# Summing all late modulation tiles in the heads, with two tile buffers in borrowed map columns

## The diff under test

All 128 turns are placed before the values stage: heads 1 to 4 hold 13 turns at their events, heads 5 and 6 hold 10, and each own chunk of heads 1 to 7 holds one. For the first 88 turns the tiles rotate over four buffers. The two new ones are the columns of heads 4 to 7 in tiles 0 to 3 of the maps `hgf` and `daf`, which no head has written yet; ScalarE waits for turn 88 before it writes a map of head 4. After that the two old buffers are used. A tile in a borrowed buffer is written as 4 pieces of 256 floats (1 KB) in each partition. The three chunk buffers that lie in the place of the tile buffers and of the condition's row now hold output chunks 0 to 2, loaded in steps 1 to 3 of the values stage.

```diff
--- before.py
+++ after.py
@@ -109,24 +109,43 @@
 ADA_TURNS = 128
 
 
-ADA_FIRST = (6, 7, 7, 8, 10, 11)
-ADA_HEAD = (0, 1, 2, 3, 4, 5, 6, 7, 8, 10, 11)
-ADA_OWN = (2, 3, 4, 5)
+ADA_FIRST = (6, 7, 7, 10, 11, 11)
+ADA_EARLIER = (0, 1, 2, 2, 3, 4, 5, 6, 7, 7, 10, 11, 11)
+ADA_LATER = (0, 1, 2, 3, 4, 5, 6, 7, 10, 11)
 ADA_LAST = (0, 1, 2, 3, 4, 5, 7, 8)
-ADA_STEPS = {m: 1 + m % 2 for m in range(KT, 2 * KT)}
+LENT = 4
 
 
 def ada_turns(h, e):
 
-    return (ADA_FIRST if h == 0 else ADA_LAST if h == HEADS - 1 else ADA_HEAD).count(e)
+    return (ADA_FIRST if h == 0 else ADA_LAST if h == HEADS - 1 else ADA_EARLIER if h <= LENT else ADA_LATER).count(e)
 
 
 def ada_own(h, i):
 
-    return int(h > 1 and i in ADA_OWN)
-
-
-assert sum(ada_turns(h, e) for h in range(HEADS) for e in range(EVENTS)) + sum(ada_own(h, i) for h in range(HEADS) for i in range(OWN_CHUNKS)) + sum(ADA_STEPS.values()) == ADA_TURNS
+    return int(h > 0)
+
+
+ADA_LENT = sum(ada_turns(h, e) for h in range(LENT + 1) for e in range(EVENTS)) + sum(ada_own(h, i) for h in range(LENT + 2) for i in range(OWN_CHUNKS))
+assert ADA_LENT % 4 == 0
+
+
+def ada_buffer(t):
+
+    return t % 4 if t < ADA_LENT else (t - ADA_LENT) % 2
+
+
+def ada_next_in(t):
+
+    return next((n for n in range(t + 1, ADA_TURNS) if ada_buffer(n) == ada_buffer(t)), None)
+
+
+def ada_turn_in(t):
+
+    return sum(ada_buffer(n) == ada_buffer(t) for n in range(t + 1))
+
+
+assert sum(ada_turns(h, e) for h in range(HEADS) for e in range(EVENTS)) + sum(ada_own(h, i) for h in range(HEADS) for i in range(OWN_CHUNKS)) == ADA_TURNS
 
 X_MOD, X_HI, X_LO = 4, (6, 8, 10, 12), (7, 9, 11, 13)
 
@@ -246,6 +265,8 @@
     dam = sb("dam", [P, NT_TILES, HO], f32r)
     daf = nc.alloc_sbuf_tensor_at("daf", [P, NT_TILES, HO], f32, offset=da_place)
     kf, ee = lf, g1
+    lent = slice(HO - 4 * OWN, HO)
+    ada_tiles = [b.rearrange("p (t n) -> p t n", t=4) for b in adab] + [m[:, 0:4, lent] for m in (hgf, daf)]
 
 
     cur[0] = start_place
@@ -317,22 +338,22 @@
     assert cur[0] <= chain_end
 
 
-    cur[0] = x_place + 4 * slab_bytes
-    IN_SLABS = 12 * slab_bytes // (4 * CW)
-    rawb = [sb(f"rawb{i}", [P, CW]) for i in range(IN_SLABS)]
-    cur[0] = x_place + 2 * slab_bytes
-    IN_LATE = 2 * slab_bytes // (4 * CW)
-    rawb += [sb(f"rawb{i}", [P, CW]) for i in range(IN_SLABS, IN_SLABS + IN_LATE)]
-    rawb += raw
     cur[0] = work
     IN_ADA = 3
-    rawb += [sb(f"rawb{i}", [P, CW]) for i in range(len(rawb), len(rawb) + IN_ADA)]
+    rawb = [sb(f"rawb{i}", [P, CW]) for i in range(IN_ADA)]
+    cur[0] = x_place + 4 * slab_bytes
+    IN_SLABS = IN_ADA + 12 * slab_bytes // (4 * CW)
+    rawb += [sb(f"rawb{i}", [P, CW]) for i in range(IN_ADA, IN_SLABS)]
+    cur[0] = x_place + 2 * slab_bytes
+    IN_LATE = IN_SLABS + 2 * slab_bytes // (4 * CW)
+    rawb += [sb(f"rawb{i}", [P, CW]) for i in range(IN_SLABS, IN_LATE)]
+    rawb += raw
     RAW_B = len(rawb)
 
     def rawb_after(i):
 
         if i < IN_SLABS:
-            return (4 * CW * (i + 1) - 1) // slab_bytes + 1
+            return (4 * CW * (i - IN_ADA + 1) - 1) // slab_bytes + 1
         return 14
 
     def slab(m):
@@ -356,7 +377,7 @@
     qb = ps("qb", 512)
 
     S = {n: nc.alloc_semaphore(n) for n in (
-        "hi_ready", "lo_ready", "chunk_used", "main_free0", "main_free1", "ada_loaded0", "ada_loaded1",
+        "hi_ready", "lo_ready", "chunk_used", "main_free0", "main_free1", "ada_loaded0", "ada_loaded1", "ada_loaded2", "ada_loaded3",
         "ada_summed", "row_ready", "cols_ready", "lam_loaded", "diag_ready", "silrow_full", "silrow_ready",
         "silc_hi", "silc_split", "ada0_hi", "ada0_lo", "cols_taken", "t_full", "t_free",
         "s_full", "qk_ready", "nmax_ready", "ee_ready", "d_ready", "gsig_ready",
@@ -551,14 +572,15 @@
 
             def ada_load(t):
 
-                sp.dma_start(adab[t % 2][:, :], wada_late[t]).then_inc(S[f"ada_loaded{t % 2}"], 16)
+                b = ada_buffer(t)
+                sp.dma_start(ada_tiles[b], wada_late[t].rearrange("p (t n) -> p t n", t=4)).then_inc(S[f"ada_loaded{b}"], 16)
 
             def ada_next():
 
                 t = next(turns)
-                if t + 2 < ADA_TURNS:
+                if ada_next_in(t) is not None:
                     sp.wait_ge(S["ada_summed"], t + 1)
-                    ada_load(t + 2)
+                    ada_load(ada_next_in(t))
 
             sp.wait_ge(S["silrow_full"], 1)
             for t in range(2):
@@ -570,6 +592,11 @@
                         load(m + RAW_A)
                 kind, h, c = ORDER[n]
                 if kind == "own":
+                    if (h, c) == (1, 0):
+                        sp.wait_ge(S["lo_ready"], EARLY + IN_PLACE)
+                        sp.wait_ge(S["rows_stored"], 64)
+                        for t in (2, 3):
+                            ada_load(t)
                     if ada_own(h, c):
                         ada_next()
                     continue
@@ -621,20 +648,19 @@
                 if m + 4 < 14:
                     slab_load(m + 4)
                 values_load(m + 2)
+                if 1 <= m <= IN_ADA:
+                    sp.wait_ge(S["ada_summed"], ADA_TURNS)
+                    load(OUT0 + m - 1)
             for m in range(KT):
                 if m + 2 < KT:
                     values_load(KT + m + 2)
-                for _ in range(ADA_STEPS[KT + m]):
-                    ada_next()
-                for i in range(IN_SLABS + IN_LATE):
+                for i in range(IN_ADA, IN_LATE):
                     if rawb_after(i) == m + 1:
                         sp.wait_ge(S["y_full"], KT + m + 1)
                         load(OUT0 + i)
-            for n in range(OUT0 + IN_SLABS + IN_LATE, N_CHUNKS):
-                if n < OUT0 + RAW_B - IN_ADA:
-                    sp.wait_ge(S["lo_ready"], OUT0 - RAW_A + n - OUT0 - IN_SLABS - IN_LATE + 1)
-                elif n < OUT0 + RAW_B:
-                    sp.wait_ge(S["ada_summed"], ADA_TURNS)
+            for n in range(OUT0 + IN_LATE, N_CHUNKS):
+                if n < OUT0 + RAW_B:
+                    sp.wait_ge(S["lo_ready"], OUT0 - RAW_A + n - OUT0 - IN_LATE + 1)
                 else:
                     sp.wait_ge(S["lo_ready"], n - RAW_B + 1)
                 load(n)
@@ -1118,6 +1144,8 @@
                 act.wait_ge(S["t_full"], use + 1)
                 if use == t_mix(0):
                     act.wait_ge(S["rows_stored"], 64)
+                if h == LENT:
+                    act.wait_ge(S["ada_summed"], ADA_LENT)
                 act.activation(dst[:, :, OWN * h:OWN * (h + 1)], tb[:, 0:NT_TILES * OWN].rearrange("p (t n) -> p t n", n=OWN), ACT.Copy).then_inc(S["t_free"], 1)
 
             def softmax(h):
@@ -1637,12 +1665,12 @@
             def ada_sum():
 
                 t = next(turns)
-                b = t % 2
+                b, half = ada_buffer(t), t % 2
                 if t == 0:
                     dve.wait_ge(S["silrow_ready"], 1)
-                dve.wait_ge(S[f"ada_loaded{b}"], 16 * (t // 2 + 1))
-                dve.tensor_tensor_reduce(adab[b][:, :], adab[b][:, :], silrow[:, b * 1024:(b + 1) * 1024], 1.0, 0.0, ALU.mult, ALU.add,
-                                         madd[:, t:t + 1]).then_inc(S["ada_summed"], 1)
+                dve.wait_ge(S[f"ada_loaded{b}"], 16 * ada_turn_in(t))
+                dve.tensor_tensor_reduce(ada_tiles[b], ada_tiles[b], silrow[:, half * 1024:(half + 1) * 1024].rearrange("p (t n) -> p t n", t=4),
+                                         1.0, 0.0, ALU.mult, ALU.add, madd[:, t:t + 1]).then_inc(S["ada_summed"], 1)
 
             for n in range(STARTED, A_CHUNKS):
                 for m in splits(n):
@@ -1711,11 +1739,7 @@
                     slab_modulate(m + 2)
                 if m == DA_STEP:
                     values_taken(0)
-                if m in ADA_STEPS:
-                    ada_sum()
                 gathered_low(m)
-                if ADA_STEPS.get(m) == 2:
-                    ada_sum()
                 if m == 0:
                     run(last, 0)
                 if m == 1:
```

## What the kernel has to compute

```python
def adaln(cond, w, b):
    m = jax.nn.silu(cond) @ w + b
    return m.reshape(m.shape[0], N_ADA, D_MODEL)

def finish_layer(h, mixed, gt1, sh2, sc2, gt2, w_out, ln1_g, ln1_b, w_ff1, w_ff2, ln2_g, ln2_b):
    y = mixed @ w_out
    h = layer_norm(ALPHA * h + gt1 * y, ln1_g, ln1_b)
    u = modulate(h, sh2, sc2)
    ff = jnp.square(jax.nn.relu(u @ w_ff1)) @ w_ff2
    return layer_norm(ALPHA * h + gt2 * ff, ln2_g, ln2_b)

def reference(...):
    # D_MODEL 2048, SEQ 512, CTX_LEN 256, 8 + 8 heads of 128, D_FF 8192, all float32
    sh1, sc1, gt1, sh2, sc2, gt2 = [m[:, j, None, :] for j in range(6)]      # m = adaln(c, ...)
    csh1, csc1, ... = ...                                                    # of adaln(c_ctx, ...)
    qd, kd, vd, qh, zf, zb, ih, gh = split_projection(modulate(h, sh1, sc1) @ w_in)
    ... = split_projection(modulate(hc, csh1, csc1) @ w_in)
    o_da = da_output(diff_attend(rope(qd), [rope(kd), kd_c], [vd, vd_c], lam), da_norm_w, lam_init)
    o_f, o_b = hgrn2_chunk_scan forwards and backwards, each from the state after the context
    o_hg = hg_output(o_f + flip(o_b), gh, hg_norm_w)
    return finish_layer(x, concatenate([o_da, o_hg]), gt1, sh2, sc2, gt2, ...)
```

## The kernel as it stood

| what | value |
|---|---|
| time, median of 3 runs | 1323.44 us (1317.6 to 1334.89) |
| the profiled execution, its own time | 1317.43 us |
| its span, slowest core (core 7) | 1315.6 us |
| spans of all cores | 1301.3 to 1315.6 us |
| TensorE busy | 1104.4 us (84%) |
| VectorE busy | 1029.1 us (78%) |
| ScalarE busy | 673.3 us (51%) |
| data moved by DMA | 338.82 MB, mean 258 GB/s |

### Profiler output for the unedited kernel

The page is one execution under the profiler, slowest core; times in us unless marked ns, Lnnn a source line. Parts: engine busy times, 40 slices in busy tenths (PEclk is TensorE's granted clock), DMA queues, the critical chain, the costliest instruction groups (busy, mean ns, idle before and its releaser), DMA issues.

```text
span 1315.6 us, 14982 instructions; the slowest of 8 cores (1301.3 to 1315.6 us)
## 1 busy us (share of the span) xinstructions
PE 1104.4 (84%) x5262; PEld 844.8 (64%) x5262; DVE 1029.1 (78%) x1393; ACT 673.3 (51%) x840; POOL 73.1 (6%) x70
## 2 busy tenths in 40 slices
PE   3777889999999999999788988774798987787674
PEld 1222578888888888877677866652655665555553
DVE  4787658787888888776898775598899998787775
ACT  3776534434353443524444422373787876676671
POOL 0233400000000000000050000001000000000000
PEclk8988989999999999999899999797999989898896
DMA  9899755888788787855545789987899999999990
GB/s 276 288 339 334 226 156 172 263 240 256 238 233 253 249 258 250 255 166 173 148 144 130 211 267 320 309 267 255 265 336 333 328 334 339 329 329 337 334 336 27
DMA packets 91753, 338.82 MB, mean 258 GB/s; under 512 B 10512, under 2 KB 10976, under 8 KB 87584
## 3 DMA queue, kind: packets, MB, share of 16 engines
q1 hardware_dynamic: 88560, 329.64, 78.7%
q10 hardware_dynamic: 2720, 6.85, 1.6%
q0 software_dynamic: 400, 1.38, 0.3%
HBM read 337.27 MB, written 0.56 MB: 257 GB/s over the span
## 4 chain that ended last, share of the span: by engine, by line
DVE 29%; DMA 29%; PE 25%; issue 6%; ACT 5%; DVEq 4%; SPq 1%; POOL 0%; ACTq 0%; POOLq 0%
DVE w L1320 15%; PE acc L743 14%; DMA rawb<-wstream 12%; DMA adab<-wada_late 7%; ACT w L1020 4%; DMA raw<-wstream 3%; DVE adab L1644 3%; PE sc L882 3%; DMA xst<-xc 3%; DMA lamv<-small 2%; PE acc L942 1%; DMA raw<-wown 1%; PE qb L761 1%; PE tb L800 1%; DVEq L1575 1%
## 5 line engine op out<-in xcount | busy, mean ns | idle before, releaser
L743 PE MATMUL acc<-x,w 128*128 128x512 f32 (+1 forms) x1920 | 371.4, 352 | 13.4 <-DVE w L1320 8.6
L1320 DVE TENSOR_TENSOR w<-rawb,w 128x1024 fp32r<-128x1024 f32 x266 | 312.8, 1220 | 52.7 <-ACT w L1020 51.3
L743 PEld LDWEIGHTS acc<-x,w 128*128 128x128 f32 x1920 | 308.3, 190 | 63.6 <-issue 13.4
L1020 ACT ACTIVATE w<-rawb 128x1024 fp32r<-128x1024 f32 x266 | 269.4, 1052 | 53.7 <-DMA rawb<-wstream 41.9
L1020 ACT ACTIVATE w<-raw 128x1024 fp32r<-128x1024 f32 (+1 forms) x146 | 152.7, 1051 | 221.3 <-DMA raw<-wown 77.7
L1320 DVE TENSOR_TENSOR w<-raw,w 128x1024 fp32r<-128x1024 f32 (+1 forms) x146 | 176.2, 1215 | 66.7 <-ACT w L1020 66.4
L1644 DVE CUSTOM_DVE_ANT_0 adab<-adab,silrow 128x1024 f32<-128x1024 f32 x128 | 155.9, 1218 | 45.2 <-DMA adab<-wada_late 44.8
L942 PE MATMUL acc<-w,fhl 128*128 128x512 f32 x512 | 146.5, 434 | 27.0 <-DVE w L1320 23.6
L987 PE MATMUL sc<-w,uhl 128*128 128x512 f32 x512 | 143.7, 423 | 24.9 <-DVE uhl L1817 9.9
L942 PEld LDWEIGHTS acc<-w,fhl 128*128 128x128 f32 x512 | 100.5, 207 | 66.3 <-ACT w L1020 27.4
L987 PEld LDWEIGHTS sc<-w,uhl 128*128 128x128 f32 x512 | 96.3, 201 | 71.6 <-issue 30.6
(11 more groups left out here) (238 smaller groups left out, 1065.4 us busy)
## 6 DMA issues: line engine op xcount, KB each, us to landing
rawb<-wstream SPq DMA_DIRECT2D x266, 512.0 KB, 18.4
adab<-wada_late SPq DMA_DIRECT2D x128, 512.0 KB, 5.1
raw<-wstream SPq DMA_DIRECT2D x101, 512.0 KB, 5.7
adar<-wada_early SPq DMA_DIRECT2D x32, 1024.0 KB, 9.4
raw<-wown SPq DMA_DIRECT2D x41, 512.0 KB, 4.9
xst<-xc ACTq DMA_DIRECT2D x16, 384.0 KB, 9.5
xkf<-xt SPq DMA_DIRECT2D x14, 384.0 KB, 5.0
mrow<-rows SPq DMA_DIRECT2D x16, 256.0 KB, 4.5
```

The costliest lines, as they stand in the source:

```text
L743: ins = pe.matmul(bank[:, lo:hi], w2[slot_of(n)][:, w, kk * P:(kk + 1) * P], x2[:, CK * j + kk, lo // OWN:hi // OWN, x, :], start=j == 0 a ...
L1020: act.activation(whi(slot)[:, 0:width(n)], buf[:, 0:width(n)], ACT.Copy).then_inc(S["hi_ready"], 1)
L1320: tt(wlo(slot)[:, 0:w], raw_of(n)[0][:, 0:w], w2[slot].bitcast(f32)[:, 0, 0:w], ALU.subtract).then_inc(S["lo_ready"], 1)
```

## Forecast, written ahead of the run

It took TensorE to bound the heads and late tiles the values stage's second half; 17 us saved there minus 5 us more waiting in the heads gave 12 us less: 1311 us, range 1294 to 1325.

## Timing with the edit

Slower: a run takes 0.76% more time than it did.

| | before | after |
|---|---|---|
| median of runs | 1325.04 us (11 runs) | 1334.52 us (11 runs) |
| profiled execution, its own time | 1317.43 us | 1334.52 us |
| span of its slowest core | 1315.6 us | 1332.7 us |

The ratio of after to before is 1.0076, with a 95% interval of 1.0047 to 1.0105: the change makes the kernel about 10 us slower. 1311 us were predicted.

The account below looks back on a forecast made before the run.

Parts of the forecast that it names:

- the gain in the values stage: Second half of the values stage: sixteen steps without late tiles take 89 instead of 106 us, 17 us saved.
- the feed-forward stage would only start earlier or later: Feed-forward stage: bound by DMA (1.00 share, 334 GB/s), buffers full at its start, so its end moves with its start.
- the cost of the added turns: Heads: TensorE's wait for the low parts of weights, 8.6 us, grows by some 5 us.
- VectorE busy for 91% instead of 83% of the time: Heads 1 to 4: added turns cost some 5 us of VectorE in about 57 us, from 83% to about 91% busy.
- 285 GB/s of its DMA estimate: Heads 1 to 4: the added turns take the DMA from 257 to some 285 GB/s.
- the borrowed buffers: Map columns: writing pieces of 1 KB may make those loads a little longer; the four buffers hide it.
- The named rival: Heads 1 to 4: turns waiting for tiles hold up weight splitting; 5 us lost in each of five heads, about 1331 us.

## Review

### Why the prediction was wrong

**The outcome.** 12 us less were predicted (1311 us), and the kernel became 10 us slower (ratio 1.0076, interval 1.0047 to 1.0105), outside the range of 1294 to 1325 us. The main cause is that the eight heads grew from 466.5 to 494.9 us: TensorE takes its work in a fixed order, and the added late tiles, with their sums on VectorE and their loads, delay results that TensorE waits for. (A head is six stripes of weights, each with two places, called events, where VectorE takes other work; a turn is the sum of one late tile.) The single largest place is the mixing, a short product late in stripe 2 that needs the matrix `dmat` of VectorE: 13.3 of the 25.6 us lost in heads 1 to 6 lie in the stretch from stripe 2 to stripe 3 that holds it. With the same 128 turns placed so that none more than before stood ahead of the mixing, this loss was 0.0 us.

**Right: the gain in the values stage.** The prediction said that without the 24 late tiles a step is bound by TensorE at 5.1 us, and that 17 us would be saved. The chain of waits after shows 4.15 + 0.95 us for each step and no late tile; the stage is 15.1 us shorter, and the output weights and the norm 2.5 us more. That the feed-forward stage would only start earlier or later is borne out roughly: it runs at a DMA share of 1.00 in both kernels, but took 391.2 us before and 396.5 after in the one profiled execution of each.

**Wrong: the cost of the added turns, "I expect this to grow by some 5 us."** The prediction took as the whole cost of the added turns in the heads that TensorE's wait for the low parts of weights, 8.6 us, would grow by 5 us, with VectorE busy for 91% instead of 83% of the time. This is the step that failed: the heads grew by 28.4 us. The wait that it named came out near: it grew by 6.4 us, from 7.8 to 14.2 us (medians of the cores). (The 285 GB/s of its DMA estimate is a slip: four more tiles of 0.52 MB in 57 us on top of 257 GB/s give about 294. Measured on core 7 were 84% and 258 GB/s from 400 to 500 us, as the heads got longer instead.) Two terms were put at nothing.

First, a wait that reads zero before has a slack, and the slack was not looked up. The matrix for the mixing was ready a median 1.4 us before TensorE took it. The change put turns at the first two chunks of the next head's weights (own chunks 0 and 1) and, in heads 1 to 4, a second turn at event 2 ahead of it, 1.2 us each, and on top of them waits for their tiles. TensorE then waited 10.1 us for it (median of the cores), where it had waited 0. The Trainium skill says in "PSUM — Partial Sum Buffer", section Engine vs sequencer instructions, that VectorE's queue is strictly first in, first out, and that matmuls keep program order. The trace agrees: `dmat`, 0.31 us long, starts at 372.76 on core 0 behind two sums, a weight split between them and a short reciprocal, and TensorE, idle for 1.54 us, has stripe 3 behind it. In head 5, just after the switch back to two buffers, the chain of waits on core 0 runs through two tiles before the mixing (start us, us, what):

```profile
485.59 5.33 DMA adab<-wada_late
...
490.94 1.22 DVE adab L1672
...
492.20 4.74 DMA adab<-wada_late
...
496.96 1.23 DVE adab L1672
...
498.35 0.33 DVE dmat L1498
...
498.71 2.28 PE tb L813 x12
```

Second, the clock. In the heads the time in which TensorE neither multiplied nor loaded weights rose from 15.2 to 33.8 us (medians of the cores), and its time at half the clock, granted 0.5, which is 1.2 instead of 2.4 GHz, rose from 8.4 to 23.9 us. While at half clock it was busy for 7.7 us before and for 22.0 us after; if the added 14.3 us would have taken half as long at the full clock, some 7.1 us are lost, an estimate. The two together, 18.6 + 7.1 = 25.7 us, are most of the 28.4 us. Of the 18.6 us of idle time, 10.1 are the wait for the mixing and 6.4 that for the low parts of weights. The Trainium skill, "TensorE: Matmul & The Clock Gate", section What's actually happening, has the clock depend on how busy the engine has been of late; the rows agree in direction, as the granted clock of one core from 400 to 500 us went from 1.00 to 0.97 while its busy time went from 98.7 to 95.0 us.

**The other half: weights.** Some 12 of the 25.6 us lie at the other stripes. In the program only two buffers hold raw chunks, and one is loaded again when its low part is taken, so both a late tile's load and a sum ahead of the low part can make the next chunk late. Of the 24 added turns, 22 were cut in two ways. With their tiles nearly not loaded but all sums done, TensorE's wait for the low parts fell from 14.2 to 6.8 us (7.8 before the change) and the loss at stripe 4 from 4.5 us to -1.1. With all tiles loaded but the 22 sums cut to 8 of 1024 columns, the wait stayed at about 14.7 us. But with both cut it was 11.5 us, and the stripes outside the mixing lost 11.3 us, nearly the 12.3 of the changed kernel. So the loads have a part in this half, and how much of it is theirs stays open: a longer stop at the mixing may give VectorE time to get ahead with the weights behind it, so that the waits do not add up one by one. That is argued, not tried. In the kernel with these turns cut on both sides, one turn in each of heads 0 to 4 put back from the end of the head (event 11) to event 8, as before, took 5.0 us off the loss, 4.4 of them at stripes 0 and 1. Moving work within the head does not free it: with the turns behind the mixing 13.3 us came back there and, on balance, 9 us were lost at the other stripes.

**Not the cause: the borrowed buffers.** The kernel before with the four buffers alone took 0.9993 of the time (0.9965 to 1.0022) with heads of 466.6 us; 32 tiles went through the borrowed map columns there, against 44 in the change. The changed kernel without the two borrowed buffers had heads of 514.0 us, 19 us longer than with them.

**The named rival.** The prediction gave 1331 us as the strongest way to end slower, by turns that wait for tiles and hold up the splitting of weights, 5 us in each of five heads. Time and size are close (3.3 to 5.6 us in heads 1 to 5), but partly by luck, as the mechanism is only in part that: VectorE's waits for tiles in the heads fell, from 13.5 to 9.6 us, and the largest loss was at the mixing, not at the splitting. With the tiles of the added turns nearly not loaded the loss at the mixing stayed (15.3 us), so the sums are enough to make it.

**Open.** With 22 turns cut to nearly nothing on both sides and the end turn put back, the heads still took 479.6 us, 13 us more than before. 5.3 us of this are the mixing in heads 5 and 6, where full turns of the next head's own chunks and only two buffers are left. The other 8 us are not told apart, and single profiled executions spread by as much from core to core. Whether the lower clock follows from the waits was not tried by itself.

### What to carry to other kernels

Before work is put into the queue of an engine that is 83% busy, list every result of that engine that the limiting engine waits for in order, and read for each how long it is ready ahead of use: this lead (for the mixing here a median of 1.4 us, and 0.05 us at its least), and not the idle share, tells how much can be put ahead of it. A wait of zero in the profile says nothing of that room. Work that already overlaps in a stage bound by something else can be worth less to move than it seems: here 17.6 us were gained where it left and 28.4 us paid where it went.

### What the runs showed of the hardware

A load of 512 KB in pieces of 1 KB for each partition's row took SyncE 0.55 us to issue, against 0.33 us for whole rows of 4 KB, and in the kernel before with four buffers landed after a median of 5.1 to 5.9 us on its eight cores, against 5.0 to 5.3 us. In the heads, 466.5 us long before and 494.9 after, 18.6 us more of idle time of TensorE went with 15.5 us more at half clock; that the one caused the other was not tried by itself.
